# Expert blocks of a mixture-of-experts encoder: transposes of the tokens and of silu(gate)*up on VectorE in 32x32 squares, tokens gathered in four pieces

## Chip, cores and metric

One core of one Trainium2 chip runs the whole program. The metric is device time in microseconds (us) of one execution, lower is better; all arithmetic is in fp32.

## What is computed

The reference is an encoder layer over 3072 tokens (2048 and 1024 of two sequences) of width 1024: two sequence mixers side by side, an output projection with a layer norm, a mixture of experts, a second layer norm. The change touches the mixture of experts. A router picks for each token two of 16 experts in one group of four; the pairs (token, expert) are sorted by expert into blocks, and for each block:

```python
def expert_block(args):
    tok, e = args
    xb = jnp.take(xt, tok, axis=0)
    hid = jax.nn.silu(xb @ w_gate[e]) * (xb @ w_up[e])
    return hid @ w_down[e]
...
y = jnp.zeros((n_tok, d), f32).at[row_tok].add(out.reshape(n_rows, d).astype(f32) * row_w[:, None])
```

`w_gate` and `w_up` are 1024x512 for each expert, `w_down` is 512x1024.

## The kernel before

The program runs its stages one after the other: projection, scans, mixers, `mix_out` (which leaves the tokens `h` and the residual `v` in HBM), `route`, and `experts`, which ends with the last layer norm.

`route` works out, mostly in a chain of small VectorE instructions, which token stands in each row of each block (`C.source`), where its result is added (`C.sink`), its two gate values (`C.row_gate`) and the expert of each block. One block has 128 rows: two streams of 64 rows (`STREAMS`, `BLK`), each of one expert. There are `NBLK` = 56 blocks.

`experts` is software-pipelined over the 56 blocks, each engine with its own loop and semaphores between them; the order on each engine is written out by hand. For block b:

- POOL, `gather`: copies the block's 128 row numbers (L2158) and issues one indirect DMA that brings 128 rows of 4 KB of `h` into `exp_h` (L2161). `add_rows`: waits until `exp_out` of a block is made, then issues two indirect DMAs of 64 rows that add it to `v` (L2178); the second waits until the first has landed. POOL's loop does `gather(b)`, then `add_rows(b - 2)`.
- PE, `turn`: eight 128x128 transposes of `exp_h` (L2203, L2207) into two PSUM banks; ACT and DVE each copy one bank to `exp_ht` (L2271, L2312). `hidden` (L2223): the 1024-deep products with `wg` or `wu`, 16 pairs of matmuls for the two streams, one stream in each half of the columns. `turn_hidden`: four transposes of `exp_hid` (L2230), copied to `exp_hid_t` by ACT (L2280). `down` (L2243): the products with `wd`.
- ACT, `gate`: silu of the gate product (L2276); `result`: half of the scale (L2286).
- DVE, `hidden`: silu(gate) * up (L2318); `result`: the other half of the scale (L2323), then the product with the scale out of two PSUM banks (L2330, L2331).
- SP loads the next block's `wg`, `wu`, `wd` (L2135), each as soon as the block before has been through with it, and only when a stream's expert changes.

PE's order in the loop is `down(b - 1)`, `hidden` of b with `wu`, with `turn(b + 1)` in its middle, `hidden` of b + 1 with `wg`, with `turn_hidden(b)` in its middle. So the transposes of the hidden product have a half phase of other matmuls before and behind them. DVE's order is `result(b - 1)`, its copy for b + 1, `hidden(b)`. `exp_h`, `exp_ht`, `exp_hid_t` and `exp_out` have two buffers each.

Of the kernel before, what the change touches and what calls it, by code (L numbers as in the profile page):

```python
# [20 lines left out]
P = 128  # L21
# [31 lines left out]
STREAMS, BLK = 2, 64  # L53
NBLK = -(-(2 * TOK // BLK + NE - 1) // STREAMS)
# [1736 lines left out]
def route(nc, C, S, b_router, w_gate, w_up, w_down):  # L1791
# [4 lines left out]
    with ExitStack() as ctx:  # L1796
# [21 lines left out]
        is_row, of_block = sb("is_row", [P, 4, SLOTS, P]), sb("of_block", [P, 4, SLOTS, 2, NBLK])  # L1818
        trash, real, tok = sb("trash", [P, 1]), sb("real", [P, NBLK]), sb("tok", [P, NBLK])
        b_here, made, steps_done, expd, counted, placed = (S(n) for n in ("b_here", "made", "steps_done", "expd", "counted", "placed"))  # L1820
        with nc.Block() as block:
# [10 lines left out]
            @block.gpsimd  # L1832
            def _(pool):
                pool.iota(down_i[:], pattern=[[-1, NE]], base=NE, channel_multiplier=0).then_inc(made, 1)
                pool.iota(starts_i[:], pattern=[[BLK, BLOCKS]], base=0, channel_multiplier=0).then_inc(made, 1)
                pool.iota(token_i[:], pattern=[[P, NT], [0, 2]], base=1, channel_multiplier=1).then_inc(made, 1)
                pool.iota(nth_row_i[:], pattern=[[1, P]], base=0, channel_multiplier=0).then_inc(made, 1)
                pool.iota(nth_block_i[:], pattern=[[1, NBLK]], base=0, channel_multiplier=0).then_inc(made, 1)

            @block.vector  # L1840
            def _(dve):
# [7 lines left out]
                dve.wait_ge(made, 5)  # L1849
                for to, of in ((down, down_i), (starts, starts_i), (token, token_i), (nth_row, nth_row_i), (nth_block, nth_block_i)):  # L1850
                    steps.then(dve.tensor_copy(to[:], of[:]))
# [101 lines left out]
                steps.then(dve.tensor_copy(C.source[:], tok[:]))  # L1953
# [9 lines left out]
                tt(C.row_gate[:, 0, :], row_gate, C.row_gate[:, 1, :], ALU.subtract)  # L1963

# [112 lines left out]
def experts(nc, C, S, h_dram, mod, w_gate, w_up, w_down, v_dram, ln_g, ln_b, out_sample, out_prompt):  # L2077
# [7 lines left out]
    with ExitStack() as ctx:  # L2085
        sb = lambda n, s, dt=F32: ctx.enter_context(nc.sbuf_tensor("exp_" + n, s, dt))
        wg, wu, wd, wg_here, wu_here, wd_here = C.wg, C.wu, C.wd, C.wg_here, C.wu_here, C.wd_here
        index, sink = sb("index", [P, 2], I32), sb("sink", [BLK, 2, STREAMS], I32)
        g2, scale = sb("g2", [P, 2, D]), sb("scale", [P, D])
        h, ht = sb("h", [P, 2, D]), sb("ht", [P, 2, KT, P])  # L2090
        silu, hid, hid_t = sb("silu", [P, DE]), sb("hid", [P, DE]), sb("hid_t", [P, 2, KD, P])
        out = sb("out", [P, 2, D])
        x0, x1, gate_b, up_b, hid_b, out0, out1 = (C.bank[n] for n in range(7))
        picked, turned, taken0, taken1, gate_mm, up_mm, down_mm, silu_done, hid_done, hid_turned, hid_taken, out0_read, out1_read = (
            S(n) for n in ("picked", "turned", "taken0", "taken1", "gate_mm", "up_mm", "down_mm", "silu_done", "hid_done",
                           "hid_turned", "hid_taken", "out0_read", "out1_read"))
# [22 lines left out]
        with nc.Block() as block:  # L2119
# [32 lines left out]
            def _(pool):  # L2152
                def gather(b, j, wait=True):
                    if wait:
                        pool.wait_ge(turned, (b - 1) * 2)
                        pool.nop(nofuse=True)
                    one = bass.ds(b, 1) if not isinstance(b, int) else slice(b, b + 1)
                    pool.tensor_copy(index[:, j:j + 1], C.source[:, one]).then_inc(picked, 1)  # L2158
# [39 lines left out]
            def _(pe):  # L2198
                def turn(b, j):
                    pe.wait_ge(h_here[j], b // 2 * 16 + 16)  # L2200
                    pe.wait_ge(taken0, b)
                    for k in range(4):
                        tr = pe.transpose(x0[:, k * P:(k + 1) * P], h[:, j, k::KT], C.ident[:])  # L2203
                    tr.then_inc(turned, 1)
                    pe.wait_ge(taken1, b)
                    for k in range(4, KT):
                        tr = pe.transpose(x1[:, (k - 4) * P:(k - 3) * P], h[:, j, k::KT], C.ident[:])  # L2207
                    tr.then_inc(turned, 1)

                def hidden(b, j, of, bank, here, done, read, between=None):  # L2210
# [4 lines left out]
                    pe.wait_ge(taken0, b + 1)  # L2215
                    pe.wait_ge(taken1, b + 1)
                    pe.nop(nofuse=True)
                    for k in range(KT):
                        if between and k == KT // 2:
                            between()  # L2220
# [5 lines left out]
                def turn_hidden(b, j):  # L2226
                    pe.wait_ge(hid_done, b + 1)
                    pe.wait_ge(hid_taken, b)
                    for k in range(KD):
                        tr = pe.transpose(hid_b[:, k * P:(k + 1) * P], hid[:, k::KD], C.ident[:])  # L2230
                    tr.then_inc(hid_turned, 1)

                def down(b, j):
                    for s in range(STREAMS):
                        pe.wait_ge(wd_here[s], b * 16 + 16)
                    pe.wait_ge(hid_taken, b + 1)
# [16 lines left out]
                turn(0, 0)  # L2253
                hidden(0, 0, wg, gate_b, wg_here, gate_mm, silu_done)
                hidden(0, 0, wu, up_b, wu_here, up_mm, hid_done, between=lambda: turn(1, 1))
                hidden(1, 1, wg, gate_b, wg_here, gate_mm, silu_done, between=lambda: turn_hidden(0, 0))
# [7 lines left out]
                turn_hidden(NBLK - 1, 1)  # L2264
# [3 lines left out]
            def _(act):  # L2268
                def take(b, j):
                    act.wait_ge(turned, b * 2 + 1)  # L2270
                    act.activation(ht[:, j, 0:4, :].rearrange("p k n -> p (k n)"), x0[:, :], ACT.Copy).then_inc(taken0, 1)  # L2271

# [4 lines left out]

                def hidden(b, j):
                    act.wait_ge(hid_turned, b + 1)
                    act.activation(hid_t[:, j].rearrange("p k n -> p (k n)"), hid_b[:, :], ACT.Copy).then_inc(hid_taken, 1)  # L2280
# [7 lines left out]
                def first():  # L2288
                    take(0, 0)
                    gate(0)  # L2290
                    take(1, 1)
                    hidden(0, 0)

                def body(b, j, more=True):
# [4 lines left out]
                    hidden(b, j)  # L2299

                def last():
                    body(NBLK - 1, 1, more=False)
                    result(NBLK - 1, 1)
# [5 lines left out]
            def _(dve):  # L2309
                def take(b, j):  # L2310
# [3 lines left out]
                def hidden(b):  # L2314
# [3 lines left out]
                    dve.tensor_tensor(hid[:], silu[:], up_b[:, :], ALU.mult).then_inc(hid_done, 1)  # L2318

                def result(b, j):  # L2320
# [3 lines left out]
                                             op0=ALU.mult, op1=ALU.add).then_inc(scale_made, 1)  # L2324
                    dve.wait_ge(scale_made, b + 1)
# [7 lines left out]
                def first():  # L2333
                    take(0, 0)
                    take(1, 1)
                    hidden(0)

                def body(b, j, more=True):
                    result(b - 1, 1 - j)
                    if more:  # L2340
                        take(b + 1, 1 - j)
                    hidden(b)

                def last():
                    body(NBLK - 1, 1, more=False)
                    result(NBLK - 1, 1)
# [10 lines left out]
def encoder(nc, A, out_sample, out_prompt):  # L2357
# [3 lines left out]
    with ExitStack() as ctx:  # L2361
# [39 lines left out]
        C.source, C.sink = kept("source", [P, NBLK], I32), kept("sink", [BLK, STREAMS, NBLK], I32)  # L2401
# [3 lines left out]
        C.route_ranked = 71  # L2405
# [48 lines left out]
```

## Time and profile before

| what | value |
|---|---|
| time, three runs | 3512.21, 3515.14, 3517.86 us (median 3515.14) |
| span of the profiled execution, first to last instruction | 3510.0 us |
| median of the timed runs less that span | 5.1 us |
| mean granted TensorE clock over the span | 0.942 |
| PE busy | 3084.6 us, 88% |
| DVE, ACT, POOL busy | 1339.3, 751.5, 671.2 us |
| expert stage, first gather to last scatter | 2137.9 to 3431.5 us of the span |

The record lists the span of the profiled execution and no other time of it. Busy times are of the whole program; the expert stage is a little over a third of it. A timeline row gives start, duration, engine, line, operation, output<-inputs, and in brackets how long the engine sat idle before it and what ended that. "issue" as a releaser means that the profile shows nothing that was waited for.

### The profile page before, as it was taken

The numbers are of one execution on the slowest core, as the hardware profiler recorded it, in microseconds if no ns is written. First come the engines' busy times: TensorE is split into PE (matmuls) and PEld (weight loads), VectorE is DVE, ScalarE is ACT, GpSimd is POOL, SyncE is SP. The second block draws the span as 40 slices with busy tenths as digits, with TensorE's granted clock in tenths as the row PEclk, the third lists the DMA queues.
The fourth block names the chain that finished last, engine by engine and source line by source line (L and its number), as shares of the span: only waits on it lengthen the run. The fifth ranks groups of instructions, "written<-read, shape, count | busy, mean of one in ns | idle before, by whom it ended". The sixth has DMA issues, their size and how long they took to land. (4 is left out here: it accounts for less than half of the span.)

```text
span 3510.0 us, 41193 instructions
## 1 busy us (share of the span) xinstructions
PE 3084.6 (88%) x13052; PEld 1410.3 (40%) x13052; DVE 1339.3 (38%) x2344; ACT 751.5 (21%) x1652; POOL 671.2 (19%) x699
## 2 busy tenths in 40 slices
PE   8999999978799726969999946999999999999990
PEld 3444444436566303534444423333333333333330
DVE  3134223449688786613343353111111111111116
ACT  1011111123699300111222210111111111111116
POOL 1000000003454113412222220111111111111113
PEclk9999999989999867989999978999999999999995
DMA  6111120146444502562222115434545445344237
GB/s 245 48 54 53 49 78 27 42 136 199 133 137 142 228 12 68 144 246 89 105 100 96 48 48 195 141 93 117 167 120 143 120 114 188 95 141 120 54 102 293
DMA packets 147269, 414.96 MB, mean 118 GB/s; under 512 B 14421, under 2 KB 58197, under 8 KB 138597
## 3 DMA queue, kind: packets, MB, share of 16 engines
q1 hardware_dynamic: 108888, 315.88, 25.4%
q0 software_dynamic: 17024, 58.73, 8.3%
q10 hardware_dynamic: 21266, 39.16, 3.0%
q8 instruction: 54, 0.88, 0.1%
q14 instruction: 37, 0.30, 0.0%
HBM read 889.26 MB, written 122.16 MB: 288 GB/s over the span
## 5 line engine op out<-in xcount | busy, mean ns | idle before, releaser
L2223 PE MATMUL bank<-wg,exp_ht 128*64 128x512 f32 x1792 | 407.6, 597 | 1.1 <-DVE exp_ht L2312 1.1
L2223 PE MATMUL bank<-wu,exp_ht 128*64 128x512 f32 x1792 | 406.2, 595 | 1.3 <-issue 1.3
L2243 PE MATMUL bank<-wd,exp_hid_t 128*64 128x512 f32 x1792 | 394.1, 592 | 0.8 <-issue 0.8
L1674 PE MATMUL bank<-mix_wo,mix_yt 128*128 128x512 f32 x768 | 346.4, 601 | 17.8 <-DMA mix_wr<-in_w_router 10.3
L2178 POOL DMA_INDIRECT v<-exp_out,exp_sink x112 | 158.4, 1414 | 1001.9 <-DVE exp_out L2331 730.3
L472 PE MATMUL bank<-w_in,pro_ht 128*128 128x512 f32 x768 | 337.4, 592 | 0.0
L472 PE MATMUL bank<-pro_ht,w_in 128*128 128x512 f32 x768 | 336.4, 593 | 0.9 <-ACT pro_ht L534 0.9
L2323 DVE SCALAR_TENSOR_TENSOR exp_scale<-exp_g,row_gate,exp_scale 128x1024 f32<-128x1024 f32 x56 | 72.0, 1285 | 488.3 <-ACT exp_scale L2286 488.3
L2243 PEld LDWEIGHTS bank<-wd,exp_hid_t 128*64 128x64 f32 x1792 | 129.1, 137 | 255.8 <-issue 255.8
L2223 PEld LDWEIGHTS bank<-wg,exp_ht 128*64 128x64 f32 x1792 | 124.3, 137 | 232.8 <-issue 226.1
L2223 PEld LDWEIGHTS bank<-wu,exp_ht 128*64 128x64 f32 x1792 | 124.0, 137 | 232.4 <-issue 225.8
L472 PEld LDWEIGHTS bank<-pro_ht,w_in 128*128 128x128 f32 x768 | 143.5, 190 | 175.1 <-issue 173.9
L1674 PEld LDWEIGHTS bank<-mix_wo,mix_yt 128*128 128x128 f32 x768 | 141.2, 191 | 179.8 <-issue 168.1
L472 PEld LDWEIGHTS bank<-w_in,pro_ht 128*128 128x128 f32 x768 | 142.3, 190 | 161.2 <-issue 161.2
L2271 ACT ACTIVATE exp_ht<-bank 128x512 f32<-128x512 f32 x56 | 33.5, 598 | 574.9 <-PE bank L2203 507.1
L347 DVE SCALAR_TENSOR_TENSOR pro_acc<-pro_raw,pro_cw,pro_acc 128x512 f32<-128x512 f32 x192 | 141.8, 751 | 5.7
L663 POOL MEMSET bas_zero<- 128x512 f32 x1 | 0.5, 524 | 713.0 <-POOLq L77 713.0
L2280 ACT ACTIVATE exp_hid_t<-bank 128x512 f32<-128x512 f32 x56 | 33.4, 597 | 428.3 <-PE bank L2230 428.3
L2330 DVE TENSOR_TENSOR exp_out<-bank,exp_scale 128x512 f32<-128x512 f32 x56 | 38.7, 691 | 224.4 <-PE bank L2243 224.4
L316 DVE TENSOR_SCALAR pro_ht<-bank,pro_scale,pro_shift 128x512 f32<-128x512 f32 x40 | 32.4, 810 | 233.8 <-PE bank L422 233.8
L1436 PE MATMUL bank<-out_e,out_bs 64*16 64x256 f32 x256 | 33.8, 408 | 96.0 <-DVE out_e L1398 93.2
L2312 DVE COPY exp_ht<-bank 128x512 f32<-128x512 f32 x56 | 38.8, 692 | 188.8 <-PE bank L2207 188.8
(348 smaller groups left out, 3946.8 us busy)
## 6 DMA issues: line engine op xcount, KB each, us to landing
wg<-in_w_gate SPq DMA_DIRECT2D x112, 2048.0 KB
wu<-in_w_up SPq DMA_DIRECT2D x112, 2048.0 KB
wd<-in_w_down SPq DMA_DIRECT2D x112, 2048.0 KB
ada_wt<-in_w_ada SPq DMA_DIRECT2D x8, 2048.0 KB, 10.5
pro_xt<-in_x SPq DMA_DIRECT2D x6, 2048.0 KB, 9.8
mix_xt<-in_x SPq DMA_DIRECT2D x6, 2048.0 KB, 12.9
v<-mix_kept_v ACTq DMA_DIRECT2D x24, 512.0 KB, 2.6
h<-mix_h ACTq DMA_DIRECT2D x24, 512.0 KB, 3.5
```

The lines of the kernel that those rows point to most:

```text
L347: tap = dve.scalar_tensor_tensor(out=acc[:, n % 2, :], in0=x_k, scalar=cw[:, c, k:k + 1], in1=acc[:, n % 2, :], op0=ALU.mult, op1=ALU.add)
L472: mul = pe.matmul(ring[o % RING][:, :], left, right, start=k == 0, stop=k == KT - 1)
L1436: mul = pe.matmul(kernel_bank[g][0:CH5, d * TC:(d + 1) * TC], bs[half(g), j, r, d, :], e[half(g), j, r, d, d * CH5:d * CH5 + TC], start=r ...
L1674: mul = pe.matmul(C.bank[2 + 2 * (a % 2) + q][:, :], yt[:, j, k, a * P:(a + 1) * P], wo[:, k, q * WIDE:(q + 1) * WIDE], start=k == 0, stop ...
L2178: pool.indirect_dma_start(out=v_dram, out_offset=bass.IndirectOffsetOnAxis(ap=sink[:, j, s:s + 1], axis=0), in_=out[rows, j, :], in_offset ...
L2223: mul = pe.matmul(bank[rows, :], ht[:, j, k, rows], of[:, s, k * DE:(k + 1) * DE], start=k == 0, stop=k == KT - 1)
L2243: mul = pe.matmul(bank[rows, :], hid_t[:, j, k, rows], wd[:, s, k * D + q * WIDE:k * D + (q + 1) * WIDE], start=k == 0, stop=k == KD - 1)
L2271: act.activation(ht[:, j, 0:4, :].rearrange("p k n -> p (k n)"), x0[:, :], ACT.Copy).then_inc(taken0, 1)
L2280: act.activation(hid_t[:, j].rearrange("p k n -> p (k n)"), hid_b[:, :], ACT.Copy).then_inc(hid_taken, 1)
L2312: dve.tensor_copy(ht[:, j, 4:KT, :].rearrange("p k n -> p (k n)"), x1[:, :]).then_inc(taken1, 1)
L2323: dve.scalar_tensor_tensor(out=scale[:], in0=g2[:, 1, :], scalar=C.row_gate[:, 1, one(b)], in1=scale[:], op0=ALU.mult, op1=ALU.add).then_i ...
L2330: dve.tensor_tensor(out[:, j, 0:WIDE], out0[:, :], scale[:, 0:WIDE], ALU.mult).then_inc(out0_read, 1)
```

## The change

The transposes leave PE. VectorE's `transpose` turns each 32x32 square inside its quadrant of 32 partitions. So that 32x32 squares are enough for the tokens, each row is cut into four pieces of 256 values (1 KB), and piece q of a token is gathered into a row of quadrant q: `gather` now copies four row numbers for each partition and issues four indirect DMAs of 128 pieces. One VectorE instruction over 128 partitions and 1024 values (read 32 bytes apart) then makes `exp_ht`, in `turn`. The hidden product is 128 x 512 in `exp_hid`; sixteen instructions of 32 partitions and 128 values each (read 16 bytes apart), one for each pair of source and target quadrant, make `exp_hid_t`. PSUM banks, PE's twelve transposes, ACT's two copies and DVE's copy for each block go. On DVE the order is now `turn(b + 1)`, `scale_rows(b - 1)`, `result(b - 1)`, `hidden(b)`. In `route`, four small matmuls spread the row numbers over the quadrants.

```diff
@@ route @@
+        quad_i, quad, piece = sb("quad_i", [P, 1], I32), sb("quad", [P, 1]), sb("piece", [P, QUADS, NBLK])
+        fan = sb("fan", [P, QUADS, P])
...
+                pe.wait_ge(fanned, QUADS)
+                pe.wait_ge(steps_done, C.route_found)
+                for a in range(QUADS):
+                    mul = pe.matmul(C.bank[3][:, a * NBLK:(a + 1) * NBLK], fan[:, a, :], tok[:], start=True, stop=True)
+                mul.then_inc(spread, 1)
...
-                steps.then(dve.tensor_copy(C.source[:], tok[:]))
+                dve.wait_ge(spread, 1)
+                ts(piece[:].rearrange("p a b -> p (a b)"), C.bank[3][:, 0:QUADS * NBLK], float(QUADS), ALU.mult, quad[:, 0:1], ALU.add)
+                steps.then(dve.tensor_copy(C.source[:], piece[:]))
@@ experts, POOL @@
-                        pool.wait_ge(turned, (b - 1) * 2)
+                        pool.wait_ge(turned, b - 1)
...
-                    pool.indirect_dma_start(out=h[:, j, :], out_offset=None, in_=h_dram,
-                                            in_offset=bass.IndirectOffsetOnAxis(ap=index[:, j:j + 1], axis=0)).then_inc(h_here[j], 16)
+                    for a in range(QUADS):
+                        pool.indirect_dma_start(out=h[:, j, a, :], out_offset=None, in_=h_dram.rearrange("t (b n) -> (t b) n", b=QUADS),
+                                                in_offset=bass.IndirectOffsetOnAxis(ap=index[:, j, a:a + 1], axis=0)).then_inc(h_here[j], 16)
@@ experts, PE @@
-                    hidden(b, j, wu, up_b, wu_here, up_mm, hid_done, between=lambda: turn(b + 1, 1 - j))
-                    hidden(b + 1, 1 - j, wg, gate_b, wg_here, gate_mm, silu_done, between=lambda: turn_hidden(b, j))
+                    hidden(b, j, wu, up_b, wu_here, up_mm, hid_done)
+                    hidden(b + 1, 1 - j, wg, gate_b, wg_here, gate_mm, silu_done)
@@ experts, DVE @@
-                def take(b, j):
-                    dve.wait_ge(turned, b * 2 + 2)
-                    dve.tensor_copy(ht[:, j, 4:KT, :].rearrange("p k n -> p (k n)"), x1[:, :]).then_inc(taken1, 1)
+                def turn(b, j, reused=True):
+
+                    dve.wait_ge(h_here[j], b // 2 * 16 * QUADS + 16 * QUADS)
+                    if reused:
+                        dve.wait_ge(up_mm, b - 1)
+                        dve.nop(nofuse=True)
+                    dve.transpose(ht[:, j].rearrange("p k (a q) -> p a k q", a=QUADS),
+                                  h[:, j].rearrange("p a (i k) -> p a k i", k=KT)).then_inc(turned, 1)
...
                     dve.tensor_tensor(hid[:], silu[:], up_b[:, :], ALU.mult).then_inc(hid_done, 1)
+                    dve.wait_ge(hid_done, b + 1)
+                    for to in range(QUADS):
+                        f = hid[:, to * SQ * KD:(to + 1) * SQ * KD].rearrange("p (i k) -> p k i", k=KD)
+                        for of in range(QUADS):
+                            square = dve.transpose(hid_t[to * SQ:(to + 1) * SQ, j, :, of * SQ:(of + 1) * SQ], f[of * SQ:(of + 1) * SQ])
+                    square.then_inc(hid_turned, 1)
...
                 def body(b, j, more=True):
+                    if more:
+                        turn(b + 1, 1 - j)
+                    scale_rows(b - 1)
                     result(b - 1, 1 - j)
-                    if more:
-                        take(b + 1, 1 - j)
-                    hidden(b)
+                    hidden(b, j)
```

In the instruction order of DVE, one turn of the expert loop for one block, before (`ISA` rows set registers):

```order
L2323 SCALAR_TENSOR_TENSOR exp_scale<-exp_g,row_gate,exp_scale 128x1024
L2328 ISA
L2330 TENSOR_TENSOR exp_out<-bank,exp_scale 128x512
L2331 TENSOR_TENSOR exp_out<-bank,exp_scale 128x512
L2311 ISA
L2312 COPY exp_ht<-bank 128x512
L2318 TENSOR_TENSOR exp_hid<-exp_silu,bank 128x512
```

and the same turn in the changed kernel (its line numbers are its own):

```order
L2299 STREAM_TRANSPOSE exp_ht<-exp_h 128x4x8x32
L2317 ISA
L2317 SCALAR_TENSOR_TENSOR exp_scale<-exp_g,row_gate,exp_scale 128x1024
L2324 ISA
L2326 TENSOR_TENSOR exp_out<-bank,exp_scale 128x512
L2327 TENSOR_TENSOR exp_out<-bank,exp_scale 128x512
L2306 TENSOR_TENSOR exp_hid<-exp_silu,bank 128x512
L2311 STREAM_TRANSPOSE exp_hid_t<-exp_hid 32x4x32 x16
```

The work on the next block's tokens has moved from behind the two products of `result` to ahead of the scale, and sixteen instructions have come in behind the hidden product.

POOL's order for one block, before:

```order
L2158 COPY exp_index<-source 128x1
L2161 DMA exp_h<-h,exp_index 128x1024
L2166 COPY exp_sink<-sink 64x2
L2178 DMA v<-exp_out,exp_sink 3200x1024
L2178 DMA v<-exp_out,exp_sink 3200x1024
```

and in the changed kernel:

```order
L2177 COPY exp_index<-source 128x4
L2181 DMA exp_h<-h,exp_index 128x256 x4
L2186 COPY exp_sink<-sink 64x2
L2198 DMA v<-exp_out,exp_sink 3200x1024
L2198 DMA v<-exp_out,exp_sink 3200x1024
```

One gather became four; the order of gather and scatters is the same.

## Rows read from the trace of the kernel before

**Rows 1.** Page, part 1: busy us of each engine, share of the span, instructions.

```profile
PE 3084.6 (88%) x13052; PEld 1410.3 (40%) x13052; DVE 1339.3 (38%) x2344; ACT 751.5 (21%) x1652; POOL 671.2 (19%) x699
```

**Rows 2.** Windows: stretch; length, busy us of each engine, clock, DMA share, GB/s.

```profile
2300.00:2900.00 600.00, 600.00 (x2860) 218.00 (x2858) 103.51 (x131) 75.09 (x107) 113.16 (x134) 1.00 0.44 121
```

**Rows 3.** Timeline of PE over one block of the loop.

```profile
2505.86 3.60 PE L2223 MATMUL bank<-wg,exp_ht 128*64 128x512 f32 x16
2509.39 0.74 PE L2230 MATMUL bank<-ident,exp_hid 128*128 128x128 f32 x4
...
2513.55 7.04 PE L2243 MATMUL bank<-wd,exp_hid_t 128*64 128x512 f32 x32
...
2520.42 3.60 PE L2223 MATMUL bank<-wu,exp_ht 128*64 128x512 f32 x16
...
2523.95 0.71 PE L2203 MATMUL bank<-ident,exp_h 128*128 128x128 f32 x4
...
2528.52 3.60 PE L2223 MATMUL bank<-wg,exp_ht 128*64 128x512 f32 x16
```

**Rows 4.** Timeline of DVE and POOL over the same block.

```profile
2506.07 0.69 DVE L2318 TENSOR_TENSOR exp_hid<-exp_silu,bank 128x512 f32<-128x512 f32 x1 [2.90 <-PE bank L2223]
...
2515.60 1.28 DVE L2323 SCALAR_TENSOR_TENSOR exp_scale<-exp_g,row_gate,exp_scale 128x1024 f32<-128x1024 f32 x1 [8.84 <-ACT exp_scale L2286]
...
2520.88 0.69 DVE L2330 TENSOR_TENSOR exp_out<-bank,exp_scale 128x512 f32<-128x512 f32 x1 [4.00 <-PE bank L2243]
...
2521.49 0.68 DVE L2331 TENSOR_TENSOR exp_out<-bank,exp_scale 128x512 f32<-128x512 f32 x1
2523.04 1.43 POOL L2178 DMA_INDIRECT v<-exp_out,exp_sink  x1 [11.20 <-DVE exp_out L2331]
...
2528.41 1.40 POOL L2178 DMA_INDIRECT v<-exp_out,exp_sink  x1 [3.94 <-DMA v<-exp_out,exp_sink]
...
2529.34 0.67 POOL L2158 COPY exp_index<-source 128x1 int32 x1
2530.82 1.01 POOL L2161 DMA_INDIRECT exp_h<-h,exp_index  x1 [0.81 <-POOL exp_index L2158]
```

**Rows 5.** Timeline of DVE in the carry scan: 128 values a partition, with and without waits.

```profile
1188.10 0.29 DVE L1293 TENSOR_TENSOR car_t<-carry_re,states 128x128 f32<-128x128 f32 x1
1188.31 0.28 DVE L1294 TENSOR_TENSOR car_t<-carry_im,states 128x128 f32<-128x128 f32 x1
1188.60 0.29 DVE L1297 TENSOR_TENSOR states<-states,car_t 128x128 f32 x1
```

**Rows 6.** Groups of PEld: weight loads for transposes, from contiguous and from spread columns.

```profile
L2230 PEld LDWEIGHTS bank<-ident,exp_hid 128*128 128x128 f32 x224 | 31.1, 208 | 46.3 <-issue 44.6 <-DVE exp_hid L2318 1.7
L2203 PEld LDWEIGHTS bank<-ident,exp_h 128*128 128x128 f32 x224 | 29.5, 196 | 58.0 <-issue 44.6 <-DMA exp_h<-h,exp_index 13.3
L1686 PEld LDWEIGHTS bank<-ident,mix_h 128*128 128x128 f32 x192 | 23.0, 144 | 23.7 <-POOL mix_h L1591 12.1 <-issue 11.6
```

**Rows 7.** Line L2161, the gather: from issue to landing.

```profile
DMA to landing us min/median/max: 4.2/4.9/13.2
```

**Rows 8.** Waits of POOL: line, waited for, us in total, times, longest.

```profile
POOL v L2178 <- DMA v<-exp_out,exp_sink: 271.6, 56, 9.1
```

**Rows 9.** Timeline of the stage's start: first gather, first product.

```profile
2137.93 1.24 POOL L2161 DMA_INDIRECT exp_h<-h,exp_index  x1 [0.91 <-POOL exp_index L2158]
...
2149.40 8.51 PE L2223 MATMUL bank<-wg,exp_ht 128*64 128x512 f32 x32 [1.06 <-DVE exp_ht L2312]
```

**Rows 10.** Timeline of the last block: hidden product, its copy, last products with wd.

```profile
3413.05 0.69 DVE L2318 TENSOR_TENSOR exp_hid<-exp_silu,bank 128x512 f32<-128x512 f32 x1 [5.52 <-PE bank L2223]
...
3414.58 0.60 ACT L2280 ACTIVATE exp_hid_t<-bank 128x512 f32<-128x512 f32 x1 [13.62 <-PE bank L2230]
...
3415.39 7.09 PE L2243 MATMUL bank<-wd,exp_hid_t 128*64 128x512 f32 x32 [0.84 <-issue]
```

**Rows 11.** Timeline of PE where both streams change experts.

```profile
3088.58 3.65 PE L2223 MATMUL bank<-wu,exp_ht 128*64 128x512 f32 x16 [1.33 <-issue]
```

More of the change, by code:

```diff
@@ L53 @@
 STREAMS, BLK = 2, 64
+SQ = 32
+QUADS = P // SQ
 NBLK = -(-(2 * TOK // BLK + NE - 1) // STREAMS)
@@ L1848, in _ @@
                 dve.wait_ge(b_here, 16)
-                dve.wait_ge(made, 5)
+                dve.wait_ge(made, 6)
                 for to, of in ((down, down_i), (starts, starts_i), (token, token_i), (nth_row, nth_row_i), (nth_block, nth_block_i)):
-                    steps.then(dve.tensor_copy(to[:], of[:]))
+                    steps.done(dve.tensor_copy(to[:], of[:]))
+                ts(quad_i[:], quad_i[:], SQ.bit_length() - 1, ALU.logical_shift_right)
+                steps.then(dve.tensor_copy(quad[:], quad_i[:]))
                 tt(prob[:], C.logits[:], row(b[:]), ALU.add)
@@ L1952, in _ @@
                 ts(tok[:], row_token, -1.0, ALU.add, 0.0, ALU.max)
-                steps.then(dve.tensor_copy(C.source[:], tok[:]))
+                C.route_found = steps.n
                 ts(trash[:], token[:, 0:1], float(TOK - 1), ALU.add)
@@ L2198, in _, with hidden @@
             def _(pe):
[L2199 to L2210, printed above, removed]
+                def hidden(b, j, of, bank, here, done, read):
                     for s in range(STREAMS):
@@ L2214, in hidden @@
                     pe.wait_ge(read, b)
-                    pe.wait_ge(taken0, b + 1)
-                    pe.wait_ge(taken1, b + 1)
+                    pe.wait_ge(turned, b + 1)
                     pe.nop(nofuse=True)
                     for k in range(KT):
-                        if between and k == KT // 2:
-                            between()
                         for s in range(STREAMS):
@@ L2224, in hidden @@
                     mul.then_inc(done, 1)
[L2226 to L2231, printed above, removed]
                 def down(b, j):
@@ L2249, in part @@
                     down(b - 1, 1 - j)
[L2250 to L2253 removed]
+                    hidden(b, j, wu, up_b, wu_here, up_mm, hid_done)
+                    hidden(b + 1, 1 - j, wg, gate_b, wg_here, gate_mm, silu_done)
                 hidden(0, 0, wg, gate_b, wg_here, gate_mm, silu_done)
[L2255 to L2256 removed]
+                hidden(0, 0, wu, up_b, wu_here, up_mm, hid_done)
+                hidden(1, 1, wg, gate_b, wg_here, gate_mm, silu_done)
                 part(1, 1)
@@ L2288, in first, with body @@
                 def first():
-                    take(0, 0)
                     gate(0)
-                    take(1, 1)
-                    hidden(0, 0)
-                def body(b, j, more=True):
+                def body(b, j):
                     gate(b)
                     result(b - 1, 1 - j)
-                    if more:
-                        take(b + 1, 1 - j)
-                    hidden(b, j)
                 def last():
-                    body(NBLK - 1, 1, more=False)
+                    body(NBLK - 1, 1)
                     result(NBLK - 1, 1)
@@ L2324, in result @@
                                              op0=ALU.mult, op1=ALU.add).then_inc(scale_made, 1)
+                def result(b, j):
                     dve.wait_ge(scale_made, b + 1)
@@ L2333, in first @@
                 def first():
-                    take(0, 0)
-                    take(1, 1)
-                    hidden(0)
+                    turn(0, 0, reused=False)
+                    turn(1, 1, reused=False)
+                    hidden(0, 0)
                 def body(b, j, more=True):
+                    if more:
+                        turn(b + 1, 1 - j)
+                    scale_rows(b - 1)
                     result(b - 1, 1 - j)
-                    if more:
-                        take(b + 1, 1 - j)
-                    hidden(b)
+                    hidden(b, j)
                 def last():
                     body(NBLK - 1, 1, more=False)
+                    scale_rows(NBLK - 1)
                     result(NBLK - 1, 1)
```

38 lines of the change are left out of this document (18 added, 20 removed).

## The prediction

> **What bounds the kernel now.** The page comes first: PE is busy 88% of the span, DVE 38%, ACT 21%, POOL 19% [rows 1]. The windows then single out the expert stage: in 600 us of it PE is busy 600 us at the full granted clock (1.00, the 2.4 GHz level), DVE 104 and POOL 113 [rows 2]. So the stage lasts as long as PE's queue, and what matters is what stands in that queue. The timeline of one block shows it [rows 3]. The gate phase of a block begins at 2505.86, the down phase at 2513.55, the up phase at 2520.42, the next gate phase at 2528.52: a block takes 22.66 us. The down phase holds 32 matmul instructions of 512 columns and nothing else, and takes 6.87 us. The other two hold as many, but last 7.69 and 8.10 us: the four transposes of the hidden product (2509.39) cost 0.82, the eight of the tokens (2523.95 and behind) 1.23. Nothing waits for DVE, ACT or POOL there.
>
> **What is removed.** Without the transposes a block takes 3 x 6.87 = 20.61 us, 2.05 less. Each sort stands in the loop's phases 55 times (the tokens of block 0 and the hidden product of block 55 lie outside, at the stage's two ends), so **-113 us** if PE's queue stays full. ACT's two copies and DVE's copy vanish too, but hid behind PE and give nothing.
>
> **What has to fit: the hidden product.** The up phase's end starts DVE's product 0.21 us later (2505.86 to 2506.07), which takes 0.69 [rows 3, 4]. Then come a wait for its own result, about 0.04, and 16 transposes; the down phase, which reads them, starts 0.21 behind the last (as in the last block, where ACT's copy ended 0.21 ahead of the products that read it [rows 10]). Only the next gate phase, 6.87 us, lies over all this. So 16t may be 6.87 - 1.15 = 5.72 us, **t = 0.357 us each**; what is over is paid in every block. No row has this operation. The nearest, 128 fp32 values a partition on DVE at one a cycle, take 0.29, follow an independent instruction at 0.21, and a dependent one at 0.33 [rows 5]. I take 0.33, as the partitions change from each transpose to the next and nothing here shows whether they overlap: 16t = 5.28, hidden, with 0.44 us to spare. Ends: 0.21 (3.4 us, hidden), and 0.50 (0.33, one more cycle for each spread value, 0.13, and 0.03 to fill a square): 8.0 us, 2.2 too much.
>
> For the low end and the middle the Trainium skill has a rule, in "VectorE: DVE Perf Modes", section "Two Vector instructions with no wait between them": an instruction that starts in another quadrant than the one before is held until that has finished. By it 0.21 is out, and 0.29 with a short gap is left; no run here shows it yet, and the sum stays, as both are hidden.
>
> **What has to fit: the tokens.** The down products of a block end as the up phase begins, at 2520.42. From there: the products with the scale end at 2522.17, the first scatter starts at 2523.04, the second, when the first has landed, at 2528.41, the row numbers are copied at 2529.34, and the gather is issued at 2530.82: +10.40 [rows 4]. New: the fourth gather is issued 3 x 1.01 later, +13.43. A gather lands 4.2 to 4.9 after its issue [rows 7]; a piece has a quarter of the bytes, so 3.5 to 4.9: +16.9 to +18.3. Then DVE's turn: 1.28 at one value a cycle (as the 128x1024 row [rows 4]), 2.35 at two. It now stands ahead of the scale (1.28) and of the next products, which without it may start at 20.61 + 0.46 = +21.07. The chain arrives at +19.6 to +22.0, middle +20.6: mostly in time. This is a ring, for those products release the next scatters. PE itself needs the tokens only at the gate phase that begins at +27.5, and DVE's hidden product starts at +27.7, while the products with the scale end at +22.4: about 5 us of lateness are taken up before PE feels any. Weight loads disturb the ring: a second scatter waited 271.6/56 = 4.85 in the mean against 3.94 undisturbed, 9.1 at most [rows 8], and a gather once landed after 13.2. Where these meet I allow **+12 us** over the stage (0.2 a block), bounds 0 and 55 (1 a block).
>
> **The smaller terms.** In `route`, four small matmuls lie beside DVE's sink and gate steps; two DVE steps behind them add 0.5. At the stage's start three more gather issues (3.0) come into the 11.5 us between the first gather and the first product [rows 9], while the turn (1.3 to 2.4) replaces PE's transposes (1.2) and a copy like the 0.69 rows of DVE, with two hand-overs of about 0.2: 1 to 0 less. Together **+3**, up to +10 if the pieces queue behind the first 12 MB of weights. In the last block nothing covers the hidden product's transposes: 0.90 + 0.04 + 5.28 + 0.21 = 6.4 us against 3415.39 - 3413.05 + 0.21 = 2.55: **+4** [rows 10]. Where both streams change experts PE already once waited 1.33 for weights [rows 11]; each window between loads shrinks by about 2, for some three loads: **+6**, bounds 0 and 12. POOL's copy of four numbers instead of one I cost at nothing: a partition still moves a few bytes in the 0.67 us that one took, and up to 0.1 more would lie in the ring's allowance.
>
> Sum: -113 + 12 + 3 + 4 + 6 = -88. From the span of 3510 that is 3422; the median of the timed runs is 5.1 us over the span, which I keep: **3427 us**. With the low transposes, no loss in the ring and none at the weights: 3427 - 12 - 6 - 2 = 3407. With the ring's and weights' upper bounds: 3476.
>
> **Rivals.** *Spread reads (slower).* The hidden product is read 16 bytes apart, the tokens 32. PE shows that this is not free: weight loads for transposes take 0.144 from contiguous columns, 0.196 and 0.208 from columns 32 and 16 bytes apart [rows 6], 0.4 to 0.5 ns more a value. On DVE that alone would give t = 0.39, 16t = 6.24, 0.5 a block over: 3427 + 29 + 1 = 3457, still a gain. But if each value costs a whole cycle more, t = 0.50, and the up end to the down start takes 9.15: a block takes 13.74 + 9.15 = 22.89, 0.23 more than now. The ring then has room, and the weights too: +13, the last block +7, start +3: 3510 + 23 + 5 = **3538**. Slower sets in at t = 0.47. For it: rows 6. Against: PE loses less than half of a DVE cycle for each value.
>
> The Trainium skill speaks against the change in the same place: "SBUF — State Buffer", section "Door 1: The DMA port swizzle", says that full rate needs two hits in each 16-byte line, and that strides are free up to 4 fp32 values at most; at 16 bytes each value is a new line. The weight loads agree in direction; by a halved rate DVE comes out at this rival's price.
>
> *The ring sets the block.* If pieces land as late as whole rows and the turn takes 2.35, the ring alone takes 22.0 - 0.46 = 21.5 us; its middle takes 20.1; the scatters' mean disturbance is 0.9. Where lateness does not drain between weight loads, a block then takes 21.0 to 22.4, middle 21.7: -53 + 13 = -40: **3475**. For it: the middle leaves only 0.5 us a block. Against: the slack of 5 us, and quarter-size pieces.
>
> **How the numbers follow.** The forecast, with the milder spread-read cost in its width (3407 to 3465): 0.58. The ring: 0.18, of which 0.04 reach no change. Spread reads at a whole cycle: 0.24, spread over 3500 to 3560: 0.18 slower, 0.06 within 0.2%, which is about what a measurement of this kernel tells from no change (7 us). So faster 0.72, same 0.10, slower 0.18. The range reaches from 3406 to 3525; above it lies some 0.15, below it 0.03.
>
> **What would show it.** Right: twelve PE groups gone, a block at 20.6 to 20.8 us, sixteen transposes from first start to last end under 5.7 us, PE never idle at the down phase except in the last block. Wrong by spread reads: transposes of 0.4 or more each, and PE idle before every down phase, released by DVE's last square. Wrong by the ring: PE idle before the gate phase or the down phase, with DVE waiting for the gather at each turn, and POOL's idle time before the first scatter near nothing. A first product later than 12 us behind the first gather would show that the start was mis-sized.

## The result: slower, and the profile after

The changed kernel takes 3557.85 us (median of four runs, 3540.34 to 3560.70) against 3514.56 before: 1.0113 times, 95% interval 1.009 to 1.0135. The forecast was 3427, its range ended at 3525. The profiled span is 3556.9 (before 3510.0), so the sum below is made against a difference of 46.9 us.

Part 1 of the page and the window over the expert stage, which answer to [rows 1, 2]:

```profile
PE 3017.0 (85%) x12388; PEld 1413.3 (40%) x12388; DVE 1767.7 (50%) x3243; ACT 684.3 (19%) x1540; POOL 835.2 (23%) x872
```

```profile
2300.00:2900.00 600.00, 540.61 (x2412) 207.97 (x2409) 293.18 (x529) 40.80 (x50) 179.06 (x200) 0.97 0.43 120
```

PE has 67.6 us less work, and yet ends later: where it was busy for 600 of 600 us it now is for 540.61, at a granted clock of 0.97 instead of 1.00. The groups of the page say whom it waits for:

```profile
L2229 PE MATMUL bank<-wg,exp_ht 128*64 128x512 f32 x1792 | 424.8, 628 | 82.4 <-DVE exp_ht L2299 82.4
L2242 PE MATMUL bank<-wd,exp_hid_t 128*64 128x512 f32 x1792 | 399.9, 598 | 54.1 <-issue 54.0
L2229 PE MATMUL bank<-wu,exp_ht 128*64 128x512 f32 x1792 | 395.7, 592 | 0.0
...
L2299 DVE STREAM_TRANSPOSE exp_ht<-exp_h 128x1024 f32<-128x1024 f32 x56 | 114.1, 2037 | 535.3 <-DMA exp_h<-h,exp_index 535.2
...
L2311 DVE STREAM_TRANSPOSE exp_hid_t<-exp_hid 32x128 f32<-32x128 f32 x896 | 360.1, 402 | 13.4
```

Two things can be read here. PE idles before the down phase (`wd`) in each block, 54.1 us in all (0.76 in a calm block, 7.46 in the last one): the sixteen squares, 0.402 us each, last longer than the gate phase that should cover them. And the gate phase (`wg`) waits 82.4 us in 14 places for the turned tokens, 17.0 of it at the stage's start, and is itself slower than the up phase (628 against 592 ns a matmul). DVE sits for 535.2 us at its turns until the tokens land.

The timeline shows the first of these in a calm block (DVE, PE):

```profile
2180.88 7.07 PE L2229 MATMUL bank<-wu,exp_ht 128*64 128x512 f32 x32
...
2187.98 0.69 DVE L2306 TENSOR_TENSOR exp_hid<-exp_silu,bank 128x512 f32<-128x512 f32 x1 [5.51 <-PE bank L2229]
...
2188.71 6.66 DVE L2311 STREAM_TRANSPOSE exp_hid_t<-exp_hid 32x128 f32<-32x128 f32 x16
...
2195.57 7.09 PE L2242 MATMUL bank<-wd,exp_hid_t 128*64 128x512 f32 x32 [0.76 <-issue]
2202.46 7.07 PE L2229 MATMUL bank<-wu,exp_ht 128*64 128x512 f32 x32
```

Sixteen squares take 6.66 us, where the gate phase leaves 5.72. Even so a calm block takes 21.58 us, 1.08 less than before [rows 3]: from the up phase at 2180.88 to the next at 2202.46. The loss is in other blocks: of the 55 distances from one up phase to the next in PE's timeline, 38 are 21.5 to 21.6 us, and 13 are 27.7 to 31.4; in those 13 the gate phase waits 3.8 to 7.5 us for the turn. DVE's turns around one of them, one row a block:

```profile
2367.07 2.06 DVE L2299 STREAM_TRANSPOSE exp_ht<-exp_h 128x1024 f32<-128x1024 f32 x1 [5.69 <-DMA exp_h<-h,exp_index]
2392.05 2.05 DVE L2299 STREAM_TRANSPOSE exp_ht<-exp_h 128x1024 f32<-128x1024 f32 x1 [9.13 <-DMA exp_h<-h,exp_index]
2421.12 2.01 DVE L2299 STREAM_TRANSPOSE exp_ht<-exp_h 128x1024 f32<-128x1024 f32 x1 [16.64 <-DMA exp_h<-h,exp_index]
2441.32 2.05 DVE L2299 STREAM_TRANSPOSE exp_ht<-exp_h 128x1024 f32<-128x1024 f32 x1 [8.29 <-DMA exp_h<-h,exp_index]
2461.31 2.05 DVE L2299 STREAM_TRANSPOSE exp_ht<-exp_h 128x1024 f32<-128x1024 f32 x1 [6.73 <-DMA exp_h<-h,exp_index]
```

They stand 24.98, 29.07, 20.20 and 19.99 us apart. The turns are tied into a ring: a turn stands ahead of the results on DVE, the results release the scatters on POOL, the scatters stand ahead of the next gather, and that gather releases the next turn. The last two distances are this ring by itself, undisturbed; the first two are the ring while weights are loaded. The same stretch on all engines:

```profile
2407.58 1.41 POOL L2198 DMA_INDIRECT v<-exp_out,exp_sink  x1 [8.46 <-DMA v<-exp_out,exp_sink]
...
2411.58 7.07 PE L2229 MATMUL bank<-wu,exp_ht 128*64 128x512 f32 x32
...
2413.86 0.95 POOL L2181 DMA_INDIRECT exp_h<-h,exp_index  x1 [0.30 <-issue]
...
2423.05 1.24 DVE L2317 SCALAR_TENSOR_TENSOR exp_scale<-exp_g,row_gate,exp_scale 128x1024 f32<-128x1024 f32 x1
2423.27 9.57 PE L2229 MATMUL bank<-wg,exp_ht 128*64 128x512 f32 x32 [4.63 <-DVE exp_ht L2299]
2424.51 0.69 DVE L2326 TENSOR_TENSOR exp_out<-bank,exp_scale 128x512 f32<-128x512 f32 x1 [0.21 <-DVE exp_scale L2317]
...
2426.70 1.45 POOL L2198 DMA_INDIRECT v<-exp_out,exp_sink  x1 [11.70 <-DVE exp_out L2327]
2432.15 1.42 POOL L2198 DMA_INDIRECT v<-exp_out,exp_sink  x1 [3.99 <-DMA v<-exp_out,exp_sink]
...
2434.56 1.03 POOL L2181 DMA_INDIRECT exp_h<-h,exp_index  x1 [0.79 <-POOL exp_index L2177]
...
2438.43 0.95 POOL L2181 DMA_INDIRECT exp_h<-h,exp_index  x1 [0.30 <-issue]
```

A weight load keeps a second scatter waiting 8.46 us instead of 3.99, and then the last piece, issued at 2413.86, reaches DVE 7.26 later, at 2421.12; the calm one of 2438.43 takes 2.89. The turn heads DVE's order, so the down products of the block before, done when the up phase began at 2411.58, lie unread until 2424.51, and the scatter that waits for them starts at 2426.70. So the next gather is late as well, with no load near it. PE runs dry for 4.63 us, and the gate phase behind takes 9.57 instead of 7.07. The windows (clock, DMA share and GB/s stand last) show why:

```profile
2411.00:2418.60 7.60, 7.60 (x36) 2.77 (x32) 0.00 (x0) 0.00 (x0) 3.09 (x5) 1.00 0.85 288
2418.60:2423.20 4.60, 0.04 (x2) 0.00 (x0) 2.08 (x2) 0.00 (x0) 0.00 (x0) 0.81 0.26 108
2423.30:2432.80 9.50, 9.50 (x32) 2.96 (x32) 9.05 (x20) 0.00 (x0) 2.10 (x2) 0.74 0.21 28
2433.20:2440.00 6.80, 6.77 (x32) 2.82 (x34) 0.00 (x0) 1.31 (x2) 4.67 (x7) 1.00 0.49 96
```

While PE idled the granted clock fell to 0.81, over the next phase it is 0.74 in the mean (partly at the lower of the two levels), and it is back at 1.00 in the phase behind.

### The profile page after: what moved, and what is told of

It reads as the page before. It is cut to its first block and busy times, and to the rows that moved or that the text cites. A ratio compares the mean times of both kernels' runs of the same rounds, so it can differ in the third digit from the quotient of the medians.

```text
span 3556.9 us, 40603 instructions
## 1 busy us (share of the span) xinstructions
PE 3017.0 (85%) x12388; PEld 1413.3 (40%) x12388; DVE 1767.7 (50%) x3243; ACT 684.3 (19%) x1540; POOL 835.2 (23%) x872
## 5 line engine op out<-in xcount | busy, mean ns | idle before, releaser
L2229 PE MATMUL bank<-wg,exp_ht 128*64 128x512 f32 x1792 | 424.8, 628 | 82.4 <-DVE exp_ht L2299 82.4
L2242 PE MATMUL bank<-wd,exp_hid_t 128*64 128x512 f32 x1792 | 399.9, 598 | 54.1 <-issue 54.0
L2229 PE MATMUL bank<-wu,exp_ht 128*64 128x512 f32 x1792 | 395.7, 592 | 0.0
L2299 DVE STREAM_TRANSPOSE exp_ht<-exp_h 128x1024 f32<-128x1024 f32 x56 | 114.1, 2037 | 535.3 <-DMA exp_h<-h,exp_index 535.2
L2311 DVE STREAM_TRANSPOSE exp_hid_t<-exp_hid 32x128 f32<-32x128 f32 x896 | 360.1, 402 | 13.4
L2198 POOL DMA_INDIRECT v<-exp_out,exp_sink x112 | 160.3, 1432 | 841.2 <-DVE exp_out L2327 562.7
L2229 PEld LDWEIGHTS bank<-wg,exp_ht 128*64 128x64 f32 x1792 | 159.2, 145 | 338.9 <-issue 338.9
L2242 PEld LDWEIGHTS bank<-wd,exp_hid_t 128*64 128x64 f32 x1792 | 148.6, 138 | 305.3 <-issue 305.3
L2269 ACT ACTIVATE exp_silu<-bank 128x512 f32<-128x512 f32 x56 | 33.4, 597 | 1188.3 <-PE bank L2229 1188.2
L2229 PEld LDWEIGHTS bank<-wu,exp_ht 128*64 128x64 f32 x1792 | 154.4, 137 | 230.2 <-issue 230.1
L2181 POOL DMA_INDIRECT exp_h<-h,exp_index x224 | 218.5, 976 | 98.9 <-issue 55.7
L1615 DVE TENSOR_TENSOR mix_v<-bank,mix_g 128x512 f32<-128x512 f32 x24 | 16.6, 692 | 227.8 <-PE bank L1676 227.8
```

The lines of the kernel that those rows point to most:

```text
L2181: pool.indirect_dma_start(out=h[:, j, a, :], out_offset=None, in_=h_dram.rearrange("t (b n) -> (t b) n", b=QUADS), in_offset=bass.Indirect ...
L2198: pool.indirect_dma_start(out=v_dram, out_offset=bass.IndirectOffsetOnAxis(ap=sink[:, j, s:s + 1], axis=0), in_=out[rows, j, :], in_offset ...
L2229: mul = pe.matmul(bank[rows, :], ht[:, j, k, rows], of[:, s, k * DE:(k + 1) * DE], start=k == 0, stop=k == KT - 1)
L2242: mul = pe.matmul(bank[rows, :], hid_t[:, j, k, rows], wd[:, s, k * D + q * WIDE:k * D + (q + 1) * WIDE], start=k == 0, stop=k == KD - 1)
L2269: act.activation(silu[:], gate_b[:, :], ACT.Silu).then_inc(silu_done, 1)
L2299: dve.transpose(ht[:, j].rearrange("p k (a q) -> p a k q", a=QUADS), h[:, j].rearrange("p a (i k) -> p a k i", k=KT)).then_inc(turned, 1)
```

## Experiments

Theory A: the turn's place in DVE's order ties late tokens into the ring of results, scatters and gathers. B: the squares and their spread reads are the loss. C: four gather issues are too late for PE whatever DVE's order. "Mean block" is the distance of the first to the last up phase in PE's timeline, over 55; before it is (3405.97 - 2157.73) / 55 = 22.70, in the changed kernel (3445.42 - 2159.30) / 55 = 23.38. All runs in the table were timed beside the kernel before, and ratios are to that; of one more, at the end, only the spacing of the squares is read.

| run | us | ratio, 95% | mean block |
|---|---|---|---|
| the change | 3557.85 | 1.009 to 1.0135 | 23.38 |
| turn behind the results | 3461.92 | 0.9827 to 0.986 | 21.59 |
| gathers one block ahead | 3463.76 | 0.9831 to 0.9864 | 21.59 |
| contiguous squares | 3525.07 | 1.0016 to 1.0035 | 22.77 |
| hidden product back on PE | 3530.46 | 1.0028 to 1.0052 | 22.99 |
| hidden product's half alone | 3530.35 | 1.0028 to 1.0063 | 22.83 |
| turn behind, contiguous squares | 3408.60 | 0.968 to 0.972 | 20.64 |
| all three | 3410.24 | 0.9686 to 0.972 | 20.63 |
| one gather of whole rows | 3464.77 | 0.9841 to 0.9875 | 21.58 |
| turn reads in order | 3509.17 | 0.9967 to 0.9994 | 22.43 |
| four gathers of 32 whole rows | 3545.29 | 1.0062 to 1.01 | 23.12 |
| no reloads | 3459.84 | 0.9831 to 0.9864 | 21.57 |

**The turn behind the results**

```diff
...
-                    if more:
-                        turn(b + 1, 1 - j)
                     scale_rows(b - 1)
                     result(b - 1, 1 - j)
+                    if more:
+                        turn(b + 1, 1 - j)
...
```

> Only VectorE's order changes: the turn of the next block's tokens stands behind the two products of result instead of ahead of the scale. In the changed kernel an undisturbed block takes 21.58 us, the mean one 23.38, so lateness costs 1.80 x 55 = 99 us of its 3558. Theory A (the turn's place ties pieces that land late into the ring of results, scatters and gathers, so that lateness is handed from block to block): the results no longer wait for pieces, the mean block falls to 21.6 to 22.0, time 3460 to 3485. Theory B (the spread reads: squares of 0.40 us and the PE waits and lower clock behind them are the loss): the block is unchanged, 3550 to 3560. Theory C (four gather issues land too late for PE whatever VectorE's order): PE's idle time before the gate phase stays near 80 us, 3535 to 3560.

The time is A's, 96 us under the change, from two lines moved. In its groups the gate phase waits 17.3 us, all of it once, at the stage's start, and takes 398.0:

```profile
L2242 PE MATMUL bank<-wd,exp_hid_t 128*64 128x512 f32 x1792 | 399.6, 598 | 48.7 <-issue 48.0
L2229 PE MATMUL bank<-wg,exp_ht 128*64 128x512 f32 x1792 | 398.0, 595 | 17.3 <-DVE exp_ht L2299 17.3
```

So of the 96 us, 82.4 - 17.3 = 65.1 were PE's wait for tokens, 424.8 - 398.0 = 26.8 the gate phase slowed down behind these waits, and 5.4 waits at the down phase.

**Gathers one block ahead**: POOL issues `gather(b + 1)` ahead of `add_rows(b - 2)`, with the tokens' two buffers as they are, since a buffer is free once it is turned.

```diff
...
-                        gather(b, j)
+                        gather(b + 1, 1 - j)
                         add_rows(b - 2, j)
...
```

> Only POOL's order changes: each gather is issued one block earlier, ahead of the two scatters it stood behind; VectorE's order is that of the changed kernel. A: pieces are in place when the turn comes, the ring is cut, mean block 21.6 to 22.0, 3460 to 3485, as with the turn behind the results. B: unchanged, 3550 to 3560. C: here too 3460 to 3485, since the pieces get a block more to land; so A and C differ in the run with the turn behind, and B differs in both.

The same gain by the other link: with DVE's order as changed, but the gather out of the ring. Together the two runs leave B and C, as worded, no room.

**Contiguous squares**

```diff
-                    dve.tensor_tensor(hid[:], silu[:], up_b[:, :], ALU.mult).then_inc(hid_done, 1)
+                    apart = lambda x: x.rearrange("p (t i k) -> p t i k", t=QUADS, k=KD)
+                    dve.tensor_tensor(hid[:].rearrange("p (t k i) -> p t i k", t=QUADS, k=KD), apart(silu[:]), apart(up_b[:, :]), ALU.mult).then_inc(hid_done, 1)
...
-                        f = hid[:, to * SQ * KD:(to + 1) * SQ * KD].rearrange("p (i k) -> p k i", k=KD)
+                        f = hid[:, to * SQ * KD:(to + 1) * SQ * KD].rearrange("p (k i) -> p k i", k=KD)
```

> Only the hidden product's place in its buffer changes: the product writes it 128 bytes apart, so that the sixteen squares read contiguous values. A and C: squares fall to 0.27 to 0.33 us each, 16 in 4.4 to 5.4 us, the fastest blocks to 20.6 to 20.9, but the mean block stays with the ring and the pieces: 22.6 to 23.4, time 3515 to 3560. B: the fastest and the mean block both fall by about 1 us: 3495 to 3510. If squares stay at 0.40, the 16-byte spread of the reads was not their price.

In the page a square falls from 402 to 303 ns; the timeline of a block has the product at 1.07 instead of 0.69 (it now writes 128 bytes apart) and the sixteen squares in 5.05:

```profile
L2312 DVE STREAM_TRANSPOSE exp_hid_t<-exp_hid 32x128 f32<-32x128 f32 x896 | 271.3, 303 | 13.4
```

```profile
2228.31 1.07 DVE L2307 TENSOR_TENSOR exp_hid<-exp_silu,bank 128x512 f32<-128x512 f32 x1 [0.21 <-PE bank L2229]
2229.41 5.05 DVE L2312 STREAM_TRANSPOSE exp_hid_t<-exp_hid 32x128 f32<-32x128 f32 x16
```

0.21 + 1.07 + 0.03 + 5.05 + 0.21 = 6.57 fits the gate phase's 6.87. Yet the kernel is still slower than before, as A had it: the ring, not the squares, holds the blocks that are late.

**Each half alone.** The hidden product's transposes go back to PE, ACT copies them (as in the kernel before), and the tokens stay with DVE:

> The hidden product's half of the change is undone (four transposes on PE, ACT's copy); the tokens stay in four pieces, turned by VectorE ahead of the scale. Undisturbed block 20.61 + 0.82 = 21.43. A and C: lateness stays as it was, mean block 22.8 to 23.4, 3520 to 3560. B: without the squares the loss is gone, mean block 21.4 to 21.8, 3447 to 3470.

And the other half alone, on the kernel before:

> The kernel before with the hidden product's half of the change alone: sixteen squares on VectorE, read 16 bytes apart; the tokens are gathered in whole rows and turned by PE as before. PE's matmuls and token transposes take 20.61 + 1.23 = 21.84 in a block; from the up phase's end to the down phase's start it takes 0.21 + 0.69 + 0.04 + 6.62 + 0.21 = 7.77 instead of 6.87, so 22.74 against 22.67 before: +0.07 x 55 = 4, and 5 in the last block. Theory A (only the turn of late pieces ahead of the results hands lateness on): every block near 22.74, 3520 to 3530. Rival (6.6 us of squares on VectorE in each block make results and scatters late by themselves): mean block over 23.0, 3540 or more.

The tokens' half alone takes 3530, within A's limits and 60 over B's: lateness comes with the tokens. The hidden half alone is at 3530.35 just over the upper limit; its mean block is 22.83, 0.13 over the one before where 0.07 was reckoned. So neither half gains anything in the form it has.

**Both repairs**

> The turn behind the results and the hidden product written so that the squares read contiguous values, both together. Theory A with squares of 0.30 us: nearly every block at 20.60, so 0.97 x 55 = 53 less than the 3461.9 of the turn behind alone: 3405 to 3415. Rival (at 20.6 us a block the ring of scatters and gathers, or the weight loads between them, becomes the bound): mean block 20.9 to 21.4, 3425 to 3455.

> The turn behind the results, contiguous squares, and each gather one block earlier. If with the first two alone the gathers cost nothing any more, this run is within 4 us of that one; if pieces still come late there, it is 10 us or more faster. If the earlier gathers get in the way of the weight loads, it is slower.

Both as A had it. With the turn behind the results and contiguous squares the kernel beats both others, 3.0% under the one before. The window that answers to [rows 2] is full again:

```profile
2300.00:2900.00 600.00, 600.00 (x2800) 217.70 (x2798) 303.35 (x610) 48.97 (x60) 214.15 (x235) 1.00 0.51 146
```

A block takes 20.60 us there, from one up phase to the next:

```profile
2307.18 7.05 PE L2229 MATMUL bank<-wu,exp_ht 128*64 128x512 f32 x32
...
2327.78 7.05 PE L2229 MATMUL bank<-wu,exp_ht 128*64 128x512 f32 x32
```

Earlier gathers add nothing to it: the two runs' times overlap (3406.80 to 3414.97, 3405.54 to 3412.36).

**What makes the ring late.** One gather of whole rows, in the changed order:

```diff
...
-                    for a in range(QUADS):
-                        pool.indirect_dma_start(out=h[:, j, a, :], ...
+                    pool.indirect_dma_start(out=h[:, j].rearrange("p a n -> p (a n)"), out_offset=None, in_=h_dram, ...
...
```

With it `route` hands over the row numbers themselves, and the turn waits for one gather.

> The changed kernel, with the order of the change, but each block's tokens come by one gather of 128 rows of 4 KB instead of four of 128 pieces of 1 KB; the turn is the same instruction, so the tokens reach PE in a wrong arrangement, and only times are compared. It has 3.8 us less of issues on POOL. Theory A (rows too land late behind weight loads, and the turn's place hands that on): mean block 22.4 to 23.3, 3505 to 3555, idle time of the turn for its tokens over 300 us. Theory C (the four issues are the loss): mean block 21.6 to 22.0, 3460 to 3480.

Here A missed, by its own wording: rows do land late (12.2 us at most, below), the turn heads DVE's order, and still no block is late. So the turn's place costs nothing by itself; what counts is how long the ring is against the block. The rows of the gather and of the turns' wait:

```profile
DMA to landing us min/median/max: 4.2/5.1/12.2
```

```profile
DVE exp_ht L2298 <- DMA exp_h<-h,exp_index: 159.7, 55, 12.4
```

With one issue and 5.1 of landing for 3.87 and 2.89, the undisturbed ring is 1.7 us shorter. Beside a weight load the difference is larger:

```profile
2389.55 1.02 POOL L2180 DMA_INDIRECT exp_h<-h,exp_index  x1 [0.81 <-POOL exp_index L2177]
...
2397.35 2.05 DVE L2298 STREAM_TRANSPOSE exp_ht<-exp_h 128x1024 f32<-128x1024 f32 x1 [3.79 <-DMA exp_h<-h,exp_index]
```

Here it takes 7.80 from the issue to the turn; in the changed kernel's stretch above it took 11.12 from the first of four issues (2410.00 to 2421.12). Three more runs weigh this: the turn shortened (its view of `h[:, j]` as "p a (k i)" instead of "p a (i k)"), the four issues kept with whole rows' packets (four gathers of 32 rows), and the disturbance taken away (the flag that an expert differs from the one before is always 0):

> The changed kernel, but the turn of the tokens reads its squares in the order in which the values lie instead of 32 bytes apart, so the tokens reach PE in a wrong arrangement; only times are compared. If the spread costs the turn a second cycle for each value, its 2.04 us become 1.1 to 1.3; if not, they stay. The undisturbed ring of the changed kernel is 3.87 (issues) + 2.85 (landing) + 2.04 (turn) + 2.67 (scale and products) + 0.91 + 5.45 (scatters) + 2.41 = 20.2 us, 1.4 under the block's 21.58, and lateness drains by no more than that a block. Theory A: with 0.8 us more of it in some 40 to 50 late blocks, 3515 to 3535. Rival (lateness is that of single gathers, the ring does not add up): 3550 or more.

> The changed kernel with four gather issues, each of 32 whole rows of 4 KB instead of 128 pieces of 1 KB: the same 3.87 us of issues, but the packets of the single gather of whole rows; the tokens reach PE in a wrong arrangement, and only times are compared. If the small pieces are the loss, time falls to near that of the single gather, 3465 to 3490. If the chain of four issues is, the ring stays at 19.5 to 21 us, and time at 3520 to 3560.

> The changed kernel without the loads of new experts' weights behind the first block's: every block uses the first experts' weights, so the outputs differ, and only times are compared. Theory A: nothing disturbs gathers and scatters, the ring of 20.2 us never holds, every block at 21.58, 3445 to 3462. Rival (the ring is too long in itself): mean block over 22, 3480 or more.

The turn read in order takes 1245 ns, 0.79 less, and the time falls by 49 us, some more than reckoned:

```profile
L2299 DVE STREAM_TRANSPOSE exp_ht<-exp_h 128x1024 f32<-128x1024 f32 x56 | 69.7, 1245 | 436.3 <-DMA exp_h<-h,exp_index 436.3
```

Four issues of whole rows bring nearly the whole loss back, so it is the chain of four issues; the packets of 1 KB account for only 12.6 us of the 93 between the change and the single gather. Without reloads the ring of 20.2 us goes round unnoticed: the time is that of the turn behind the results, and a second scatter waits 4.2 us at most instead of 9.6. Its row, and that of the change:

```profile
POOL v L2198 <- DMA v<-exp_out,exp_sink: 224.1, 56, 4.2
```

```profile
POOL v L2198 <- DMA v<-exp_out,exp_sink: 278.5, 56, 9.6
```

**Squares and quadrants.** Against the run with both repairs, each square is read from the quadrant that it is written to; one run, of which only the spacing of the squares is read:

```diff
...
-                            square = dve.transpose(hid_t[...], f[of * SQ:(of + 1) * SQ])
+                            square = dve.transpose(hid_t[...], f[to * SQ:(to + 1) * SQ])
...
```

> The turn behind the results and contiguous squares, but each square is turned from the quadrant it is written to, so the quadrant changes at three of the sixteen starts instead of at twelve or more; the down products get wrong rows, and only the squares' spacing is looked at. If a start in another quadrant is what holds a square until the one before has ended, the sixteen fall from 5.05 us to 3.3 to 4.6; if squares follow each other that way whatever the quadrant, they stay at 5.0 to 5.1.

```profile
2313.85 3.58 DVE L2312 STREAM_TRANSPOSE exp_hid_t<-exp_hid 32x128 f32<-32x128 f32 x16
```

From 5.05 to 3.58: at the twelve starts where only the quadrant that is read from changed, holding cost 0.12 us each. The rule of the Trainium skill that the prediction cited ("VectorE: DVE Perf Modes", "Two Vector instructions with no wait between them") is borne out.

## Why the prediction was wrong

Both losses stood in the prediction as rivals, and neither had its size. The two steps that failed are the price of a square and the allowance for the ring. Against the span, 46.9 us later than before:

- **Removed, -113**: right. With everything hidden a block takes 20.60 us (both repairs), as forecast.
- **t = 0.33 a square, 16t = 5.28 hidden**: failed. A square takes 0.402, sixteen 6.66 us, 0.42 each, over the limits of 0.357 and 5.72. A calm block takes 21.58 instead of 20.61: 0.97 x 55 = +53, and contiguous squares give back 3461.92 - 3408.60 = 53.3. What 0.33 left out is the spread of the reads. The run with contiguous squares shows this: 0.303 in order, so 0.099 us for 128 values, 0.77 ns each. The turn gives the same, (2.04 - 1.245) / 1024 = 0.78 ns. The spread-read rival had two prices, 0.4 to 0.5 ns (as PE's weight loads [rows 6]) and one cycle; the truth lies between them. The passage of the Trainium skill that the prediction cited ("SBUF — State Buffer", "Door 1: The DMA port swizzle") names a penalty for each access that crosses to a new line, and no size. The runs agree in direction, with 0.77 ns. The prediction's price for a halved rate, 0.13 us for 128 values or 1.0 ns each, is not reached.
- **The ring, +12 (bounds 0 and 55)**: this step failed most. It cost (23.38 - 21.58) x 55 = +99; the run without reloads, 98 under the change, confirms it. The undisturbed ring came out right, middle 20.1 against 20.0 to 20.2 measured, in part by luck: the issues take 3.87 instead of 3.03, the last piece lands in 2.89 instead of 3.5 to 4.9. Wrong was to set "about 5 us of lateness" against every late piece as if each block began on time, and to allow 0.2 us a block for what is left. Lateness comes in lumps: in one load the scatter is 4.5 late and the gather 4.4, and as the late turn holds up the result, it goes into the next round of the ring, which drains only 21.58 - 20.2 = 1.4 us a block. Turns 25 and 29 us apart follow each other, the 5 us are gone, and PE pays the rest, with a clock that falls while it waits. The rival "the ring sets the block" had this mechanism, at 21.7 a block; it reckoned with a mean disturbance of 0.9 us. Of its signs, DVE's wait for the gather came at 54 of the 56 turns, but POOL's idle time before the first scatters is not near nothing: 562.7 us, 10 a block, as the results that it waits for come late too (11.70 at 2426.70).
- **Weights, +6**: not seen apart from the ring; the up phase never waits in the changed kernel.
- **Start +3, last block +4**: from the first gather to the first up phase it takes 2159.30 - 2136.50 = 22.8 against 2157.73 - 2137.93 = 19.8: +3.0, of which 1.6 shows, since that gather came 1.4 earlier. The last up to the last down phase takes 3459.95 - 3445.42 = 14.53 against 9.42: +5.1. Both are nearly right, the first by luck: the first product comes 13.1 us behind the first gather (2136.50 to 2149.62, past the 12 that the prediction named as a sign), 1.6 later than before, and the other 1.4 is the first gate phase, which is slower.

The 0.33 was the step between two instructions that read contiguous values, from 1188.60 to the row behind those of [rows 5]:

```profile
1188.93 0.29 DVE L1298 TENSOR_TENSOR states<-states,car_t 128x128 f32 x1
```

Worked together: -113 + 53 + 99 + 2 + 5 = +46. Since 53 and 99 are taken from the mean and the calm block, the sum tests only the ends of the stage; that the two parts are what they are called rests on the runs that take each away. With contiguous squares and the turn behind the results both failed steps vanish, and 3408.6 lies 18 under the forecast, its low end at 3406.

That the loss needs the turn ahead of the results, the four issues and the reloads, all three, is shown: taking away any one brings 3460 to 3465. Why a piece lands 4.4 us later beside a weight load was not tried.

## What to carry to other kernels

An order on one engine that puts a wait for a DMA ahead of work that releases the next DMA makes a ring; compare its undisturbed length with the period, for the difference is all the lateness that drains in a round. Reckon disturbances as lumps, at the worst that the trace shows for each link, several links at once, and not as a mean per block. Where an operand's layout can be chosen by the instruction that writes it, let that one pay for the spread and the many small readers behind it read in order.

## What was not expected of the hardware

Four indirect DMAs in a row start 1.25 to 1.32 us apart on POOL (2410.00, 2411.32, 2412.61, 2413.86), 0.30 of it between them, where 1.01 was reckoned. A gather of 128 pieces of 1 KB lands in 2.6 us at least and 3.0 in the median, one of 128 rows of 4 KB in 4.2 and 4.9 [rows 7]. One of 32 rows of 4 KB, as many bytes as the pieces, takes 2.7 and 3.0 (four gathers of 32 whole rows). The product on DVE that writes 128 bytes apart takes 1.07 us instead of 0.69, 0.74 ns more a value, close to the price of a spread read; it is paid once, on 512 values, where the squares paid it on 2048.
